# Waiting for activation slices two by two, and copying the norm scales before the first weight splits

### Which function is being tuned?

```python
def _rmsnorm(x, gain, eps=NORM_EPS):
    xf = x.astype(jnp.float32)
    y = xf * lax.rsqrt(jnp.mean(xf * xf, axis=-1, keepdims=True) + eps)
    return (y * gain.astype(jnp.float32)).astype(x.dtype)
...
def _swiglu(h, w_gate, w_up, w_down):
    return (jax.nn.silu(h @ w_gate) * (h @ w_up)) @ w_down
...
# first block, the first thing computed in it:
        x = x + 0.5 * _swiglu(_rmsnorm(x, g[0]), ffn_w_gate[layer, 0], ffn_w_up[layer, 0], ffn_w_down[layer, 0])
...
# second block; for each of its two layers:
        x = _layer_norm(alpha * x + 0.5 * _swiglu_2(x, ffn1_w_gate[i], ffn1_w_up[i], ffn1_w_down[i]),
                        ln_gain[i, 0], ln_bias[i, 0])
        y = _nsa(x, ...) if i == 0 else _hgrn2(x, ...)
        x = _layer_norm(alpha * x + y, ln_gain[i, 1], ln_bias[i, 1])
        x = _layer_norm(alpha * x + 0.5 * _swiglu_2(x, ffn2_w_gate[i], ffn2_w_up[i], ffn2_w_down[i]),
                        ln_gain[i, 2], ln_bias[i, 2])
...
# in _nsa and _hgrn2 the first step is a projection
    h = x @ w_in
```

### What was edited?

The wait for all low halves before the first product of `proj_T` is replaced by a wait for two more of them at every second slice of the first column. The transpose and copy of the norm scales are emitted ahead of the first weight splits, so that the copy stands before both `lo_unit` on VectorE. TensorE's order is the same: its transpose of the scales stays the last thing before the norm's transposes.

```diff
@@ -430,6 +430,8 @@
                     for s in range(2, 2 * npairs + 2):
                         lo_unit(dve, 0, s, A0)
 
+            fresh = counts["xp"] - KC
+
             @block.tensor
             def _(pe):
                 def products(i, s):
@@ -439,12 +441,13 @@
                         pe.wait_ge(a_lo_done, i * 4 + (n + 5))
                         for k in range(KC):
                             w = slice(k * P, k * P + P)
+                            if s == 0 and u == 0 and k % 2 == 0:
+                                pe.wait_ge(xlo_done, fresh + k + 2)
                             for m, (wp, xp) in enumerate(PASSES):
                                 ins = pe.matmul(bank[4 + s % 2][:, u * T:u * T + T], (hi_a, lo_a)[wp][:, n % 4, w],
                                                 (act_hi, act_lo)[xp][:, k, :], start=(k == 0 and m == 0),
                                                 stop=(k == KC - 1 and m == 2))
                         ins.then_inc(a_used, 1)
-                pe.wait_ge(xlo_done, counts["xp"])
                 if loops:
                     with pe.Fori(0, loops) as i:
                         products(i, 0)
@@ -605,7 +608,6 @@
             base = counts["xp"]
             counts["xp"] += nk
             if base == 0:
-                gain_columns()
                 load_constants()
 
             @block.tensor
@@ -715,6 +717,8 @@
             diagonal(1)
 
             if counts["xp"] == 0:
+                gain_columns()
+
                 @block.scalar
                 def _(act):
                     hi_unit(act, 0, 0, (0, 0, 0, 0), 0)
```

### What did one profiled run look like?

One profiled execution on the slowest core, in us unless ns is written; L12 is line 12 of the kernel. 1 busy time (PEld: TensorE's weight loads), 2 busy tenths in 40 slices (PEclk: granted clock), 3 DMA queues, 4 the chain that ended last, 5 costly groups with the idle time before them and its releaser, 6 DMA issues.

```text
span 2214.0 us, 36961 instructions
## 1 busy us (share of the span) xinstructions
PE 2132.6 (96%) x13288; PEld 1815.1 (82%) x13288; DVE 1569.1 (71%) x2482; ACT 1224.3 (55%) x1738; POOL 192.4 (9%) x193
## 2 busy tenths in 40 slices
PE   9999999999999988999999998799999999999996
PEld 7888888888888885888888887578878888977885
DVE  6776696777777664677777765777778675878765
ACT  6555723655555465655565546855546554446552
POOL 2001051000000030000000010010002001421000
PEclk9999999999999997999999999999999999999998
DMA  8664513666566441677576634057647663545762
GB/s 252 181 192 124 151 51 96 187 180 192 154 196 191 136 132 39 190 225 238 153 216 180 184 100 150 12 180 209 197 144 218 185 192 107 153 133 172 218 187 69
DMA packets 474540, 358.07 MB, mean 162 GB/s; under 512 B 13792, under 2 KB 440105, under 8 KB 474452
## 3 DMA queue, kind: packets, MB, share of 16 engines
q1 hardware_dynamic: 470128, 344.83, 52.4%
q0 software_dynamic: 4064, 11.92, 1.7%
q10 hardware_dynamic: 260, 0.10, 0.0%
HBM read 355.73 MB, written 1.07 MB: 161 GB/s over the span
## 4 chain that ended last, share of the span: by engine, by line
PE 87%; DVE 6%; ACT 5%; issue 1%; DMA 0%; POOL 0%; SPq 0%; DVEq 0%; ACTq 0%; POOLq 0%
PE bank L948 30%; PE bank L974 21%; PE bank L950 15%; PE bank L493 5%; PE bank L443 4%; ACT arena L2772 1%; DVE lo_a L366 1%; PE bank L3108 1%; PE bank L3146 1%; PE bank L1182 1%; PE bank L600 1%; ACT hi_a L360 1%; DVE stat L755 1%; DVE x_res L575 1%; PE bank L3013 1%
## 5 line engine op out<-in xcount | busy, mean ns | idle before, releaser
L948 PE MATMUL bank<-act_split,hi_a 128*128 128x512 f32 x2816 | 1003.5, 399 | 6.1 <-DVE act_split L652 6.1
L950 PE MATMUL bank<-act_split,lo_a 128*128 128x256 f32 x2816 | 790.9, 281 | 0.0
L366 DVE TENSOR_TENSOR lo_a<-raw_a,hi_a 128x1024 fp32r<-128x1024 f32 x484 | 583.5, 1244 | 135.4 <-ACT hi_a L360 132.3
L948 PEld LDWEIGHTS bank<-act_split,hi_a 128*128 128x128 f32 x2816 | 529.8, 188 | 136.9 <-issue 7.6
L360 ACT ACTIVATE hi_a<-raw_a 128x1024 fp32r<-128x1024 f32 x484 | 495.7, 1055 | 116.3 <-PE bank L950 56.8
L950 PEld LDWEIGHTS bank<-act_split,lo_a 128*128 128x128 f32 x2816 | 532.4, 189 | 7.0 <-issue 0.7
L916 DVE TENSOR_REDUCE hf<-bank 128x256 f32<-128x512 f32 x176 | 121.5, 690 | 313.1 <-PE bank L950 313.1
L885 ACT ACTIVATE hi_b<-raw_b 128x1024 fp32r<-128x1024 f32 x176 | 186.4, 1059 | 200.9 <-PE bank L974 200.7
L974 PE MATMUL bank<-hi_b,h_hi 128*128 128x512 f32 x704 | 276.6, 393 | 0.4
L974 PE MATMUL bank<-lo_b,h_hi 128*128 128x512 f32 x704 | 275.9, 392 | 0.0
L974 PE MATMUL bank<-hi_b,h_lo 128*128 128x512 f32 x704 | 274.0, 389 | 0.0
(11 more groups left out here) (484 smaller groups left out, 2479.9 us busy)
## 6 DMA issues: line engine op xcount, KB each, us to landing
raw_a<-in_ffn_w_gate SPq DMA_DIRECT2D x176, 512.0 KB, 5.2
raw_a<-in_ffn_w_up SPq DMA_DIRECT2D x176, 512.0 KB, 6.2
raw_b<-in_ffn_w_down SPq DMA_DIRECT2D x176, 512.0 KB, 3.5
raw_a<-in_hgrn_w_in SPq DMA_DIRECT2D x32, 512.0 KB, 4.3
raw_a<-in_even_w_in SPq DMA_DIRECT2D x24, 512.0 KB, 4.8
raw_a<-in_nsa_w_in SPq DMA_DIRECT2D x16, 512.0 KB, 4.8
raw_a<-in_even_w_out SPq DMA_DIRECT2D x8, 512.0 KB, 4.0
raw_a<-in_odd_w_out SPq DMA_DIRECT2D x8, 512.0 KB, 4.2
```

The source lines that it names most:

```text
L366: dve.tensor_tensor(lo_a[:, slot, :], raw_a[:, slot, :], hi_a[:, slot, :].bitcast(F32), ALU.subtract).then_inc(a_lo_done, 1)
L948: pe.matmul(parts[:, :].rearrange("p (m t) -> p m t", m=2), hi_a[:, n % 4, w], act_split[:, :, k, :], start=(k == 0), stop=False)
L950: return pe.matmul(parts[:, 0:T], lo_a[:, n % 4, w], act_hi[:, k, :], start=False, stop=(k == KC - 1))
```

### How fast was the old version?

| | |
|---|---|
| three runs | 2219.45, 2219.28, 2214.47 us (median 2219.28) |
| profiled execution | 2216.07 us, span 2214.0 us |
| TensorE busy, weight loads | 96%, 82% of the span |
| VectorE, ScalarE, GpSimd busy | 71%, 55%, 9% |
| chain that ended last | PE 87%, DVE 6%, ACT 5%, issue 1% |
| L443 matmuls (`proj_T`) | high weights x512, 283 ns median; low weights x256, 283 ns median |
| TensorE's waits, 14 to 60 us | one, 3.3 us, for the low halves of L652 |
| TensorE's waits, 1854 to 1960 us | one, 2.8 us, for the low halves of L849 |

### Did it help?

About level: a run takes 0.31% less time than it did.

The changed kernel takes 2210.09 us (median of 20 runs, 2205.33 to 2218.80) against 2217.99 us (20 runs, 2214.47 to 2222.95). The ratio is 0.9969, with a 95% interval of 0.9961 to 0.9977: faster by 6.9 us, with 5.1 to 8.7 us as the interval. The profiled execution took 2210.52 us, its span is 2208.6 us against 2214.0 before.

A forecast was written before the change was run, and what follows sets the result against it. The prediction took TensorE, busy for 96% of the span, to bound the kernel. Savings of 1.0 + 2.2 + 1.6 = 4.8 us (3.2 if the clock drops all the same) went with a forecast of 2214.3 us, range 2209.5 to 2218.0.

The forecast's parts named there:

- TensorE bounds the kernel: Whole kernel: TensorE is busy for 96% of the span, so only gaps in front of fresh work count.
- HGRN, 2.2 us by overlap and 1.6 us by the clock: HGRN mixer's 2.79 us wait: six of eight slices done before it ends save 2.2 us; avoided half clock saves 1.6.
- The clock falls because of the idle time: Behind the HGRN wait: idle time is followed by 3.2 us at half clock, costing 1.6 us, expected to go.
- The start, 1.0 us: First feed-forward layer: copying norm scales ahead of the weight splits takes 1.0 us off the path.
- The earlier product at the start: First product of the feed-forward layer moves from 14.45 to about 13.4 us.
- The NSA mixer gives nothing: NSA mixer: bias flips fill the wait, so nothing comes of the change there.
- The sum, 4.8 us: Whole kernel: 1.0 + 2.2 + 1.6 = 4.8 us saved, or 3.2 if the clock drops all the same.
- the side that was given 0.25: Whole kernel: faster by over 0.3%, chance 0.25.
- the one that was given 0.70: Whole kernel: time within 0.3% of before, chance 0.70.
- The way to slower: Throttle falls elsewhere, or column-loop waits break the matmul stream, 0.1 us for each of some 40: 2221 us; slower 0.05.

### Why was the prediction right, and which term was too small?

The cause of the 6.9 us: TensorE waits less at two places behind a norm, and the stretch of 3.4 us at half clock that followed each wait no longer comes. In HGRN 0.15 of 2.79 us of waiting is left. At the start 2.4 to 2.6 of 3.3 us are left, so there the clock is the larger part. The change removes 3.9 us at HGRN's first column (the same in all three profiles that have the new waits) and 2.0 to 2.2 us at the start (in all three that have the moved copy). A filler below is a matmul whose result nobody reads.

- **TensorE bounds the kernel, so only waits ahead of fresh products count: right.** Both steps were still there hundreds of microseconds later; the one at the start changed by less than 0.4 us in 750 us. No later weight wait took them back in the changed kernel.
- **HGRN, 2.2 us by overlap and 1.6 us by the clock: right.** Measured 3.92 us. With the wait only filled by three filler matmuls, no product begun early, the same place gave 1.49 us: that is the clock's part, and the 2.4 us left are the overlap's. They are 0.2 more than was forecast: before, the first product began 0.34 us behind the end of the last low half (1853.50 to 1853.84), and in the changed kernel the last pair began 0.06 us behind it (1852.23 to 1852.29).
- **The clock falls because of the idle time: right, and shown at both places.** In the kernel before, the granted clock was 0.50 for 3.2 us behind the HGRN wait and 0.54 for 3.7 us behind the start's. These are the two levels, 1.2 and 2.4 GHz. At these two places it fell behind every wait of 2.8 to 3.6 us (six, in five profiles), within 0.4 to 1.5 us of the first product. It stayed at 1.00 in all profiles that filled the wait, and in all three that cut the start's wait to 2.4 to 2.6 us. The Trainium skill, page "TensorE: Matmul & The Clock Gate", section "What's actually happening", says that the gate sets the rate by how busy the engine has been of late. At these two places the traces agree. The length of a wait alone does not decide it: a wait of 2.43 us in the MLA mixer was followed by half clock within 1.5 us in the kernel before and in both profiles of the changed one. That 0.8 us less was enough at the start was therefore not foreseeable from these rows, and why it was enough stays open.
- **The start, 1.0 us: the term that was mis-sized.** The gain there was counted as an earlier product alone, with no clock term, although the profile before had the same half clock behind that wait as behind HGRN's. Measured: a step of 2.0 to 2.2 us, of which 0.5 to 0.7 us is the earlier product and 1.3 to 1.5 us the clock. With three fillers in that wait and the copy where it was, the clock's part was 1.3 us: the first product came 0.15 us later and all behind it 1.19 us earlier.
- **The earlier product at the start was itself forecast right, but one event moved under it.** From the start of ScalarE's second weight split to the first product it was 4.36 us before and 3.25 after, 1.1 us saved where 1.0 was forecast. But ScalarE waits for a weight transfer there, which landed early in the one profile before (split at 10.09 us; in others with the old order 10.23 to 10.65, with the new order 10.52 to 10.74). Four profiles have the old order and no filler that holds the first product up; it comes at 14.45, 14.92, 14.86 and 14.60 (mean 14.71). The three of the new order (13.99, 13.77, 13.77; mean 13.84) are 0.9 us earlier.
- **The NSA mixer gives nothing: right.** Bias flips (matmuls that the mixer has to do in any case) fill that wait, and the difference between the two traces stays at -3.5 us from its first column on, for over 70 us.
- **The sum, 4.8 us.** With 0.9 and 1.4 us at the start and 3.9 in HGRN it is 6.2 us, inside the measured 5.1 to 8.7. The forecast time (2214.3 us) was taken off a median of three runs (2219.28) that stood 1.3 us above that of twenty; less 4.8 it is 2214.5. So of the miss of 4.2 us, 1.3 is the time it started from, 2.1 the gain that was not counted (6.9 less 4.8), and 1.0 the difference between the medians (7.9) and the ratio's 6.9, less the 0.2 between 2214.5 and 2214.3. The time fell in the range (2209.5 to 2218.0), near its lower end. The measured ratio, 0.9969, lies just beyond 0.3%, on the side that was given 0.25 and not on the one that was given 0.70; its interval holds the bound (6.7 us).
- **The way to slower** (the added waits break the stream of matmuls, or the throttle falls elsewhere): the first did not occur. The difference between the traces stayed within 0.02 us through the columns of NSA (1292 to 1364 us) and through those of HGRN behind the first (1858 to 1900 us). Nor did its price come out of its own terms: 0.1 us for each of 40 waits, which no row bears out, makes 2218.3 us on top of the forecast, and not 2221. The second occurs in single runs. One profiled run of the changed kernel lost 4.9 us in the MLA mixer at a mean clock of 0.68 where the kernel before had 0.77, and its span was 2215.0 us, while another gained 1.5 us there. With the new waits alone, 1.5 us went again 120 us behind HGRN, in a longer stretch at half clock. No run shows that the change makes such stretches more frequent, and none rules out a small effect.

### What carries over to other kernels?

A wait of TensorE can have two prices: its own length, and a half-clock stretch that follows it, which cost 1.3 to 1.5 us at each of the two places here. Look at the granted clock behind the wait before pricing a change that fills it. Start on the first slices as soon as they are there, or, where that cannot be done, put filler matmuls of the right length in the gap: three of them at each of two places made the old kernel 0.18% faster (ratio 0.9970 to 0.9994). When single runs scatter more than the change is worth, match the same matmul in two traces and read the steps. Each half of the change alone had a ratio of 0.9992 with an interval that holds 1, while its step stood out at 2.2 and 3.9 us.

### What did the runs show of the hardware that was not expected?

- The scatter between runs goes with the granted clock. Of 20 runs of the changed kernel, the four with a mean clock of 0.981 took 2216.28 to 2218.80 us, the other sixteen (0.983 to 0.990) 2205.33 to 2214.84. In the profiles the largest differences arise in the MLA and NSA mixers, where TensorE idles often (it was busy for 51.3 of 60 us from 834 us and for 43.9 of 60 from 1364, in the kernel before). The Trainium skill, page "TensorE: Matmul & The Clock Gate", section "What's actually happening", says that the gate's watching is free-running, not tied to the kernel's start. Clocks that differ among runs of one program agree with that, though no run here shows the cause.
- One f32 filler matmul of 512 columns is two rows in the trace and took 0.91 us (2.74 us for three). So a count of rows is not a count of matmuls in the source.
- The moment at which the start's second weight unit was ready moved by 0.65 us between profiles. A single pair of profiles showed the first product only 0.46 us earlier, for 0.9 on average.
- A wait as short as 2.14 us, at 295 to 298 us, was followed by half clock within 1.5 us in the kernel before and in both profiles of the changed one. With the new waits alone it was not.
